# Few-token slots chosen one expert ahead, with the routing, the first unit and the last step reordered, in a two-layer trunk with top-2-of-8 experts

## The edit

- In a many-token slot `e` (0, 2, 4, 6), step 6 of VectorE now makes two matrices for later slots: `pick_g` for slot `e + 1` and `pick` for slot `e + 2`. Few-token slots make neither any more.
- After the routing, the register load stays first on TensorE and the gather of slot 0 comes before the branch. ScalarE and VectorE split two weight halves between the two halves of the gathered tokens, and the first two quarter products of a slot wait for the first half of its tokens only.
- The first weight unit arrives in two transfers and is split in two pieces, with half of the activation blocks between them. The identity is made by GpSimd with a memset and two selections instead of being loaded.
- At the end, the hidden values of the last step are turned in the middle of the outer product of the step before; the last outer product finishes output half 0 before it begins half 1, and copying, spreading, adding and storing follow in that order.

The cut diff (declarations of semaphores and the form for many tokens in one expert are left out):

```diff
+        EARLY, LATE = slice(0, HALF), slice(HALF, 2 * HALF)
+        def split_first_hi():
+            nc.scalar.wait_ge(first_loaded, 16)
+            nc.scalar.activation(w_hi[:, 0, EARLY], ring[:, 0, EARLY], ACT.Copy).then_inc(first_hi, 1)
+        def split_rest_hi():
+            raw = wait_raw(nc.scalar, 0)
+            nc.scalar.activation(w_hi[:, 0, LATE], raw[:, LATE], ACT.Copy).then_inc(hi_ready[0], 1)
+        def split_first_lo():
+            nc.vector.wait_ge(first_hi, 1)
+            nc.vector.tensor_tensor(w_lo[:, 0, EARLY], ring[:, 0, EARLY], w_hi[:, 0, EARLY].bitcast(F32), ALU.subtract)\
+                .then_inc(first_lo, 1)
+        def split_rest_lo():
+            wait_hi(nc.vector, 0)
+            nc.vector.tensor_tensor(w_lo[:, 0, LATE], ring[:, 0, LATE], w_hi[:, 0, LATE].bitcast(F32), ALU.subtract)\
+                .then_inc(lo_ready[0], 1)
         n_split = len(plan.splits)
...
                     wait_freed(n - SLOTS)
+                if n == 0:
+                    sp.dma_start(ring[:, 0, EARLY], drams(plan.units[0][0])[:, EARLY]).then_inc(first_loaded, 16)
+                    sp.dma_start(ring[:, 0, LATE], drams(plan.units[0][0])[:, LATE]).then_inc(loaded[0], 16)
+                    continue
                 sp.dma_start(ring[:, n % SLOTS, :], drams(plan.units[n][0])).then_inc(loaded[n % SLOTS], 16)
...
-            for q in range(4):
+            for i, q in enumerate((0, 2, 1, 3)):
                 t, n = divmod(q, 2)
                 cols = slice(512 * n, 512 * n + 512)
-                sp.wait_ge(x_added, 4 * (E - 1) + q + 1)
+                sp.wait_ge(x_added, 4 * (E - 1) + i + 1)
                 sp.dma_start(out[0, P * t:P * t + P, cols], x_tok[:, t, cols]).then_inc(out_stored, 16)
...
         def _(pool):
+            pool.memset(ident, 1.0).then_inc(ident_ones, 1)
+            pool.wait_ge(ident_ones, 1)
+            for sign in (1, -1):
+                ins = pool.affine_select(out=ident, in_=ident, compare_op=ALU.is_ge, fill=0.0, base=0, pattern=[[-sign, P]],
+                                         channel_multiplier=sign)
+                if sign == 1:
+                    ins.then_inc(ident_ones, 1)
+                    pool.wait_ge(ident_ones, 2)
+                else:
+                    ins.then_inc(ident_set, 1)
             pool.memset(u_pad[:, :, 0:PAD], 0.0)
...
-                w, wl = parts(pe, ukey, "p (k c) -> p k c", KT)
+                if plan.index[ukey] == 0:
+                    w, wl = (part[:, 0, :].rearrange("p (k c) -> p k c", k=KT) for part in (w_hi, w_lo))
+                else:
+                    w, wl = parts(pe, ukey, "p (k c) -> p k c", KT)
                 wait_free(pe, key)
...
                     for k in range(KT):
+                        if plan.index[ukey] == 0 and t == 0 and k == 0:
+                            pe.wait_ge(first_lo, 1)
+                        if plan.index[ukey] == 0 and t == 0 and k == KT // 2:
+                            wait_lo(pe, 0)
                         if k_guard and t == 0 and k % 2 == 0:
...
-            pe.wait_ge(ident_loaded, 16)
+            pe.wait_ge(ident_set, 1)
             pe.wait_ge(gains_loaded, 16 * 2)
...
-            def inner_few(kind, i, toks, b):
+            def inner_few(kind, i, toks, b, gathers=None):
                 for q in range(4):
+                    if gathers is not None and q == 2:
+                        pe.wait_ge(hg_ready, 2 * gathers + 2)
                     m = ex.first[(kind, i, 0)] + q
...
-            def outer_few(i):
+            def outer_few(i, amid=None):
                 first, final = i % S_MOE == 0, i % S_MOE == S_MOE - 1
                 for c in range(4):
+                    if c == 2 and amid:
+                        amid()
                     outs = [(act_hi[:, i % 2, CAP * c:CAP * c + CAP], slice(512 * n, 512 * n + 512), bank[n][:, :]) for n in range(2)]
...
-            def inner(kind, i, tiles, rank):
+            def inner(kind, i, tiles, rank, gathers=None):
                 for q in range(4):
+                    if gathers is not None and q == 2:
+                        pe.wait_ge(hg_ready, 2 * gathers + 2)
                     outs = [(h_hi[:, 2 * q + k, toks], h_lo[:, 2 * q + k, toks], slice(MU * k, MU * k + MU), bank[b][:, :])
...
+            def turn_hidden(i):
+                pe.wait_ge(prod_done, i + 1)
+                if i >= 1:
+                    pe.wait_ge(act_done, i)
+                for c in range(4):
+                    hidden = sil[:, i % 2, P * c:P * c + P]
+                    if i // S_MOE in SMALL:
+                        last = pe.matmul(bank[2][:, P * c:P * c + FEW], hidden, fold[:, :], start=True, stop=True)
+                    else:
+                        last = pe.transpose(bank[2][:, P * c:P * c + P], hidden, ident)
+                last.then_inc(turned, 1)
+            def last_outer():
+                m0 = ex.first[("w2", STEPS - 1, 0)]
+                for n in range(2):
+                    for c in range(4):
+                        r = ex.rank[m0 + c]
+                        w, wl = (part[:, r % AHEAD, 512 * n:512 * n + 512] for part in (half_hi, half_lo))
+                        if n == 0:
+                            pe.wait_ge(half_hi_done, r + 1)
+                            wait_half_lo(pe, m0 + c)
+                        both = act_hi[:, (STEPS - 1) % 2, CAP * c:CAP * c + CAP]
+                        pe.matmul(bank[n][:, :], both, w, start=False, stop=False)
+                        last = pe.matmul(bank[n][:, :], both, wl, start=False, stop=c == 3)
+                    last.then_inc(last_summed, 1)
             def gathered_experts():
-                for c in range(2):
-                    gather(0, c, 5 + 2 * c)
                 for i in range(STEPS + 1):
...
                         if s == 0:
-                            pe.wait_ge(hg_ready, 2 * e + 2)
+                            pe.wait_ge(hg_ready, 2 * e + 1)
                         if i >= 2:
...
                         if e in SMALL:
-                            inner_few("h1", i, tile, 4 + i % 2)
+                            inner_few("h1", i, tile, 4 + i % 2, e if s == 0 else None)
                         else:
-                            inner("h1", i, [(tile, 4 + i % 2)], ex.rank.get)
-                    if i >= 1:
-                        pe.wait_ge(prod_done, i)
-                        if i >= 2:
-                            pe.wait_ge(act_done, i - 1)
-                        for c in range(4):
-                            hidden = sil[:, (i - 1) % 2, P * c:P * c + P]
-                            if (i - 1) // S_MOE in SMALL:
-                                last = pe.matmul(bank[2][:, P * c:P * c + FEW], hidden, fold[:, :], start=True, stop=True)
-                            else:
-                                last = pe.transpose(bank[2][:, P * c:P * c + P], hidden, ident)
-                        last.then_inc(turned, 1)
+                            inner("h1", i, [(tile, 4 + i % 2)], ex.rank.get, e if s == 0 else None)
+                    if 1 <= i < STEPS:
+                        turn_hidden(i - 1)
                     if i < STEPS:
...
                             pe.wait_ge(ys_copied, e)
-                        if (i - 1) // S_MOE in SMALL:
-                            outer_few(i - 1)
+                        if i == STEPS:
+                            last_outer()
+                        elif (i - 1) // S_MOE in SMALL:
+                            outer_few(i - 1, (lambda: turn_hidden(STEPS - 1)) if i == STEPS - 1 else None)
                         else:
...
                                                      act_lo[:, (i - 1) % 2, CAP * c:CAP * c + CAP], 0)], ex.rank.get)
-                pe.wait_ge(ys_copied, E)
                 pe.wait_ge(gates_copied, E)
-                for q, b in enumerate((3, 2, 4, 6)):
-                    spread(E - 1, q, b)
+                for n in range(2):
+                    pe.wait_ge(ys_copied, E + n)
+                    for q, b in ((n, (3, 2)[n]), (2 + n, (4, 6)[n])):
+                        spread(E - 1, q, b)
...
             most_tokens = pe.value_load(most_i[0:1, 0:1])
+            for c in range(2):
+                gather(0, c, 5 + 2 * c)
             with pe.If(most_tokens > CAP):
...
                 act_e.dma_start(gain_rows[c0:c0 + KT, :, :], src.rearrange("l (k p) -> k l p", p=P)).then_inc(gains_loaded, 16)
-            act_e.dma_start(ident, table[:, C_ID:C_ID + P]).then_inc(ident_loaded, 16)
...
-                hi_until(m if n == 0 else m + 1)
                 if n == 0:
+                    split_first_hi()
+                    done[0] = 1
                     wait_drained(act_e, "gains")
+                else:
+                    hi_until(m + 1)
                 for j in range(4):
+                    if n == 0 and j == 2:
+                        split_rest_hi()
                     wait_ready(act_e, (which, l, j))
...
```

(57 more changed lines are left out.)

## The program it belongs to

```python
def swiglu(h, w1, w3, w2):
    return (jax.nn.silu(h @ w1) * (h @ w3)) @ w2

def moe_ffn(h, router, w1, w3, w2):
    t = h.reshape(B * S, D)
    logits = (t @ router).astype(jnp.float32)
    top_v, top_i = lax.top_k(logits, TOP_K)
    top_w = jax.nn.softmax(top_v, axis=-1)
    gates = jnp.sum(jax.nn.one_hot(top_i, N_EXPERTS, dtype=jnp.float32) * top_w[..., None], axis=1)
    out = jnp.zeros_like(t)
    for e in range(N_EXPERTS):
        out = out + gates[:, e:e + 1] * swiglu(t, w1[e], w3[e], w2[e])
    return out.reshape(B, S, D)

def reference(x, ...):
    ...
    for l in range(DEPTH):
        h = rmsnorm(x, norm1_g[l])
        proj = h @ w_in[l]
        ...
        merged = jnp.sum(gates * br, axis=2)
        x = x + merged @ w_out[l]
        h2 = rmsnorm(x, norm2_g[l])
        x = x + (swiglu(h2, ...) if l % 2 == 0 else moe_ffn(h2, ...))
    return x
```

## Baseline

| quantity | value |
|---|---|
| median of 3 runs | 1568.26 us (1567.37 to 1569.19) |
| profiled execution | 1566.76 us, its span 1565.0 us |
| busy over the span: TensorE, VectorE, ScalarE | 97%, 81%, 69% |
| chain that ended last | TensorE 68%, VectorE 21%, ScalarE 6% |
| window 640 to 665 us (routing, first expert begins) | TensorE 21.14, VectorE 16.46 us of 25, granted clock 0.86 |
| window 690 to 715 us (many-token slot) | TensorE 25.00, VectorE 22.36 us of 25 |
| window 840 to 865 us (few-token slot) | TensorE 23.73, VectorE 25.00, ScalarE 23.12 us of 25 |
| window 1540 to 1565 us (the last) | TensorE 18.04, VectorE 14.27 us of 25, granted clock 0.93 |

### Its profile

The page is one execution under the profiler, slowest core; times in us unless marked ns, Lnnn a source line. Parts: engine busy times, 40 slices in busy tenths (PEclk is TensorE's granted clock), DMA queues, the critical chain, the costliest instruction groups (busy, mean ns, idle before and its releaser), DMA issues.

```text
span 1565.0 us, 22464 instructions
## 1 busy us (share of the span) xinstructions
PE 1513.6 (97%) x8524; PEld 1265.4 (81%) x8524; DVE 1268.9 (81%) x1422; ACT 1082.5 (69%) x1301; POOL 15.6 (1%) x31
## 2 busy tenths in 40 slices
PE   7999999999999999699999999999999999999997
PEld 7999959999899995588777888777888777888675
DVE  5887845454677864698899988899988999988997
ACT  5785343333458551587898877898877889878895
POOL 3000000000000000000000000000000000000000
PEclk9999999999999999899999999999999999999999
DMA  9545345545453541699999999999999999999992
GB/s 273 192 162 176 121 180 196 189 179 189 144 189 135 186 165 41 252 422 421 414 415 415 421 389 344 360 414 417 421 370 353 370 407 422 421 357 345 385 419 102
DMA packets 64870, 460.52 MB, mean 294 GB/s; under 512 B 7434, under 2 KB 7798, under 8 KB 9334
## 3 DMA queue, kind: packets, MB, share of 16 engines
q1 hardware_dynamic: 63734, 457.22, 74.5%
q0 software_dynamic: 832, 1.74, 0.8%
q10 hardware_dynamic: 192, 0.08, 0.0%
HBM read 457.96 MB, written 1.05 MB: 293 GB/s over the span
## 4 chain that ended last, share of the span: by engine, by line
PE 68%; DVE 21%; ACT 6%; issue 3%; DMA 1%; POOL 0%; SPq 0%; ACTq 0%; DVEq 0%
DVE w_lo L583 14%; PE bank L1011 9%; PE bank L1012 9%; PE bank L1015 9%; PE bank L732 8%; PE bank L733 8%; PE bank L734 8%; PE bank L777 4%; PE bank L968 3%; PE bank L971 3%; ACT w_hi L577 1%; PE bank L1048 1%; ACT w_hi L535 1%; DVE w_lo L543 1%; PE bank L980 1%
## 5 line engine op out<-in xcount | busy, mean ns | idle before, releaser
L583 DVE TENSOR_TENSOR w_lo<-arena,w_hi 128x1024 fp32r<-128x1024 f32 x482 | 566.5, 1219 | 39.0 <-ACT w_hi L577 33.2
L577 ACT ACTIVATE w_hi<-arena 128x1024 fp32r<-128x1024 f32 x482 | 489.3, 1054 | 73.9 <-PE bank L1015 67.2
L543 DVE TENSOR_TENSOR w_lo<-ring,w_hi 128x2048 fp32r<-128x2048 f32 x89 | 203.7, 2291 | 145.4 <-ACT w_hi L535 144.3
L732 PE MATMUL bank<-h_hi,w_hi 128*128 128x256 f32 x992 | 283.3, 286 | 2.9 <-DVE h_lo L1519 1.7
L733 PE MATMUL bank<-h_lo,w_hi 128*128 128x256 f32 x992 | 280.6, 283 | 0.0
L734 PE MATMUL bank<-h_hi,w_lo 128*128 128x256 f32 x992 | 280.6, 283 | 0.0
L535 ACT ACTIVATE w_hi<-ring 128x2048 fp32r<-128x2048 f32 x89 | 170.2, 1914 | 118.1 <-PE bank L734 79.8
L583 DVE TENSOR_TENSOR w_lo<-ring,w_hi 128x1024 fp32r<-128x1024 f32 x174 | 205.6, 1219 | 14.7 <-ACT w_hi L577 12.9
L577 ACT ACTIVATE w_hi<-ring 128x1024 fp32r<-128x1024 f32 x174 | 177.6, 1055 | 28.9 <-PE bank L1015 24.8
L732 PEld LDWEIGHTS bank<-h_hi,w_hi 128*128 128x128 f32 x992 | 190.2, 192 | 5.3 <-issue 2.9
L733 PEld LDWEIGHTS bank<-h_lo,w_hi 128*128 128x128 f32 x992 | 190.3, 192 | 0.5
(11 more groups left out here) (283 smaller groups left out, 2174.3 us busy)
## 6 DMA issues: line engine op xcount, KB each, us to landing
arena<-in_moe_w SPq DMA_DIRECT2D x246, 1024.0 KB, 8.1
ring<-in_moe_w SPq DMA_DIRECT2D x90, 1024.0 KB, 8.1
ring<-in_ffn_w SPq DMA_DIRECT2D x33, 1024.0 KB, 4.8
ring<-in_w_gate SPq DMA_DIRECT2D x32, 1024.0 KB, 4.8
ring<-in_w_in SPq DMA_DIRECT2D x16, 1024.0 KB, 5.2
ring<-in_w_branch SPq DMA_DIRECT2D x8, 1024.0 KB, 4.8
ring<-in_w_out SPq DMA_DIRECT2D x8, 1024.0 KB, 4.8
x_tok<-in_x SPq DMA_DIRECT2D x2, 512.0 KB, 3.8
```

The costliest lines, as they stand in the source:

```text
L543: nc.vector.tensor_tensor(w_lo[:, m % LO, :], raw, w_hi[:, m % HI, :].bitcast(F32), ALU.subtract)\
L577: nc.scalar.activation(half_hi[:, r % AHEAD, :], raw_of(n)[:, HALF * (m % 2):HALF * (m % 2) + HALF], ACT.Copy)\
L583: eng.tensor_tensor(half_lo[:, r % AHEAD, :], raw_of(m // 2)[:, HALF * (m % 2):HALF * (m % 2) + HALF], half_hi[:, r % AHEAD, :].bitcast(F3 ...
L732: pe.matmul(out_, a[0], b[0], start=start, stop=False)
```

## Expected

VectorE was taken to set the pace in few-token slots, busy for all of a 25 us window. Gains of 3.6 + 3.2 + 2.0 + 1.5 = 10.3 us, less 1 us for overlaps, gave 1559.0 us, range 1555.5 to 1563.0.

## On the chip

Run time stayed within half a per cent, down by 0.33%.

The changed kernel takes 1562.89 us (median of 7 runs, 1561.78 to 1564.0) against 1568.43 us for the kernel before in the same sessions. The ratio is 0.9967, with a 95% interval of 0.9957 to 0.9977: 5.5 us less, where 9.3 us less was forecast.

What follows compares the result with a forecast made beforehand.

Steps and rivals of the forecast that it cites:

- the few-token slots: Expert slots where VectorE sets the pace: seven pairs of choices leave, at 0.51 us each, taking off 3.6 us.
- The end: Last outer product and output: no 1.17 us wait for the copy, and some slow matmuls may go; 1.5 us.
- the second: At the end, some of the slow matmuls of the last outer product may go; counted within the 1.5 us.
- the last outer product can't start earlier: At the end: VectorE's own order is unchanged, so no earlier start; TensorE waits in the middle of the step before.
- The routing: After the routing: earlier gather and first expert product, and VectorE begins its lag as much earlier; 3.2 of 3.6 us counted.
- the branch, once out of the way of the gather, costs nothing: After the routing: without the branch between, the gather begins up to 1.9 us earlier and the product directly follows its end.
- the earlier product: After the routing: the first expert product follows the gather's end directly, 1.7 us sooner.
- The start: First weight unit: two pieces and an identity there at once; after waiting for the second piece, 2.0 us won.
- an earlier first product moves everything behind it: At the start: products begin about 3 us sooner, then wait for the second piece; 2.0 us counted for the kernel.
- the first half would be there sooner than the whole: At the start: split in two pieces instead of one from 8.35 us, letting products start about 3 us sooner.
- The way to a slower kernel: Extra pairs in step 6 eat VectorE's lead before few-token slots, a stall keeps half clock, routing and start give nothing: 1573 us.
- the half clock that it feared behind the new stall: Before the last turn: a new 2 us stall keeps 24 matmuls at half clock, 0.2 us each.

## Afterwards

### Why the prediction was right in sign and too large

**The forecast** was 1559.0 us. By the ratio, the change gives 1563.1 us on the base of that forecast (0.9967 times 1568.26), just above its upper end of 1563.0. The main cause of what was gained is that seven pairs of choices left the slots where VectorE sets the pace (3.70 us), with 2.9 us more at the end; the main cause of what is missing is that the new start and the new routing gave nothing. The sum had four terms; two were met or exceeded, two failed.

**Main cause of the gain: the few-token slots, expected 3.6 us, measured 3.70.** VectorE splits the weights without a pause there (25.00 us of a 25 us window), so each pair of choices that it no longer makes takes 0.51 us off the time. The many-token slots, where TensorE fills the window, took them up without cost. With these choices put back alone, the expert slots took as long as before the change, to 0.01 us, and the kernel took 1565.38 us instead of 1562.89.

**The end, expected 1.5 us, measured 2.9: a term sized too small.** The forecast named both parts but counted the second as a chance. The spread no longer waits for the copy (1.17 us). The hidden values are turned in the middle of the outer product before, which breaks one idle time of 2.63 us into waits of 1.61 and 0.73 us; the last outer product then ran its 16 matmuls in 3.9 us instead of 5.4, at a granted clock of 1.00 instead of 0.93 over the last window. No run put the end back alone, and the shorter idle time does not always keep the clock up: with only the gather moved back behind the branch, the same end had the same wait of 1.60 us, the clock fell behind it, and the stage took 0.6 us longer. So the typical gain may lie somewhat below 2.9 us. The forecast's step that the last outer product can't start earlier was right (1551.71 against 1551.56 us, with VectorE's order in front of it unchanged).

**The routing, expected 3.2 us, measured 0.06: the step failed that the branch, once out of the way of the gather, costs nothing.** The gather did start 1.9 us sooner after its choice. But the branch to the expert code moved behind it, where nothing hid it: TensorE stood idle 3.87 us between the gather and the first expert product, with the tokens written for 3.1 us of that. Then it ran at half the clock for a while (0.43 us a matmul, which is 1.2 GHz for 512 columns, against 0.23). With the gather alone moved back behind the branch, the product followed it without a gap, 5.92 instead of 9.30 us after its start, and 1.77 us were won by the routing. The Trainium skill ("Advanced Engine Details and Errata", Control Flow Timing) gives about 108 ns for a compare and branch; the idle time here is 3.87 us for the branch with whatever the engine must do to go on in the new code, so for such a branch the measured gap decides. What part of it is the fetch of code was not measured. VectorE's own read and branch shows too: 5.55 us idle, put down to issue, before its first work on the gathered tokens.

The forecast also counted the earlier product in full. Even in the run without the exposed branch, of 2.51 us at the first product 1.77 were left at the third step. The expert weights begin to load only when the order of the experts is known: their first transfer is issued 9.14 us after the logits before the change, after it and in that run alike. From there the DMA engines are full (share 1.01, about 420 GB/s, still so from 690 to 715 us); ScalarE waited for weights there (0.90 us at 652.30 us). That these waits took the rest back is likely but not shown.

**The start, expected 2.0 us won, no gain measured: the step failed that an earlier first product moves everything behind it.** With the old start put back alone the kernel took 1562.41 us against 1562.89, which is inside the noise. In the profiled execution the start lost 3.9 us, by the medians about 1.1 us. The first product did come earlier, but by less than the 3 us that the forecast counted: at 11.4 to 12.8 us in five traces with two transfers, against 13.59 and 14.54 us in two with the old start. In the changed kernel's trace three things stood behind it. The first products ran 0.21 us apart until 15.3 us, where they had been 0.12 us apart, so that the first small convolution product was already 0.52 us late (25.84 against 25.32 us). Then TensorE stood 3.36 us at a wait where it had stood 0.97. Then the clock fell behind that wait (granted clock 0.57 from 36 to 40 us, 1.00 before), which put the same products 1.5 us further back.

The forecast did not look at that wait. VectorE's order has the wait for the attention parameters in front of the fourth unit's split, and a product sooner at the start does not make these parameters land sooner (28.6 to 29.4 us with one transfer for the first unit, 28.9 to 31.6 us with two, where nothing was changed about their issue). So TensorE only reached the wait sooner. With VectorE's split of the fourth unit alone moved ahead of the parameter wait, TensorE's wait vanished, the sums over q and k came 1.64 us earlier than before the change, near the 2.0 us of the forecast, and the kernel took 1559.91 us. How much of that the old start would have gained by the same reordering was not tried.

A second step was wrong beside it: that the first half would be there sooner than the whole. It was split from 8.05 to 9.46 us in five traces, the whole unit in one transfer from 8.35, 9.29 and 9.10 us. Counted from that split, GpSimd's parameter loads, which wait for the second unit, went out 4.02 to 4.04 us later in four traces with two transfers and 2.71 to 2.75 us later in three with one. So the second transfer pushed the parameters back by 1.3 us. With one transfer alone the kernel took 1560.51 us, but its interval overlaps that of the changed kernel. To let the parameters be issued sooner is no cure: then the convolution rows were late, TensorE waited 7.54 us for them, and the kernel took 1566.69 us.

**The way to a slower kernel** that the forecast named, in which the extra choices eat VectorE's lead before a few-token slot, did not occur: each choice that left gave its 0.5 us. Of the half clock that it feared behind the new stall one trace showed a little, the 0.6 us at the end told above.

### What to carry to other kernels

Work that is moved from a stretch where its engine sets the pace to one where another engine does can be won in full (3.70 us here, 3.6 counted); read from the windows which is which, and count instructions. Work that is moved ahead of a wait wins nothing if the next wait on the way hangs on something else: follow the start forward through the next two or three brackets, and through the order of the engine that releases each, before adding up. A branch to new code cost TensorE 3.87 us here where it had nothing else to wait for; leave it where the engine is waiting anyway.

### What the runs showed of the hardware

**The granted clock after the same idle time differs from one execution to the next.** Between the layers, around 415 us, TensorE idles 2.90 us in every trace, and the code there is the same. It idles once more, for 0.65 us, ahead of the first product in most of them (0.86 and 0.96 us in two). The first product behind it, in the changed kernel and in the run with the fourth unit first:

```profile
422.76 0.36 PE L772 MATMUL bank<-w_hi,h_hi 128*128 128x256 f32 x1 [0.65 <-DVE h_lo L1606]
```

```profile
417.37 0.55 PE L772 MATMUL bank<-w_hi,h_hi 128*128 128x256 f32 x1 [0.65 <-DVE h_lo L1606]
```

The windows beside them (columns as above) from the run with the fourth unit first:

```profile
415.00:420.00 5.00, 4.35 (x20) 3.98 (x20) 3.31 (x9) 4.53 (x9) 0.00 (x0) 0.50 0.00 0
420.00:425.00 5.00, 5.00 (x41) 5.00 (x40) 2.29 (x1) 0.37 (x2) 0.00 (x0) 0.91 0.24 56
```

In that run the products go on at half the clock. Between 410 and 432 us it loses 1.4 us against the kernel before (from 1.45 to 0.03 us ahead); the run with the choices put back loses 1.7 us in the same place, the changed kernel nothing. These two runs also have one more idle time there, of 0.59 us (at 414.75 us in the run shown), which no other trace has. The Trainium skill ("TensorE: Matmul & The Clock Gate", Back-to-back issue gap) gives N/1.2 and N/2.4 + 2.5 ns, 213 and 109 ns for 256 columns; the trace agrees at half clock, with 0.21 us between matmuls behind the fall at 36.5 us in the changed kernel, and nearly at full clock, with 0.12 us ahead of it. One such gap more or less at half clock moves this kernel by 1.4 us or more, which is a good part of the spread of its runs, and more than some of the effects looked for here.

**The landing of the first weights varies by more than a microsecond** with nothing changed ahead of it in the program: the first split, which waits for it, began at 8.05, 8.26, 8.33, 8.93 and 9.46 us in five traces of the same start. A single trace says little about an effect of a microsecond there.

**So does the clock of the first products.** In the two traces of the old start the first weight products came 0.12 us apart from the first on (before) and 0.21 us apart until 20.0 us (old start put back). The second trace was 0.9 us late at the first product and 3.4 us late at the first small convolution product (28.68 against 25.32 us).
